# Four instead of six direct pairs in each FFN, and the activation differences formed on VectorE

## The edit

`DIRECT` goes from 6 to 4, so that each FFN has 18 frames. The four differences of the activations' halves move from GpSimd to VectorE (`t_difference`). The orders of ScalarE and VectorE in the direct stage are rewritten for the shorter stage.

```diff
--- before.py
+++ after.py
@@ -43,7 +43,7 @@
 assert sorted(sum(DOWN_TILES, [])) == list(range(FK)) and len(DOWN_PARTS) == SLOTS
 
 
-DIRECT = 6
+DIRECT = 4
 PAIRS = FK - DIRECT
 assert DIRECT % 2 == 0 and PAIRS % 2 == 0
 UP_GRANULES = 2 * DIRECT + SLOTS * PAIRS
@@ -722,27 +722,21 @@
                 direct_hi(r, 6)
                 silu(r, 1)
                 direct_hi(r, 7)
+                t_rounded(r, T_B11)
                 if r == 0:
                     act.wait_ge(row_ready, 1)
                     act.dma_start(bias_rows, bias_row[:, :]).then_inc(bias_stored, 16)
-                t_rounded(r, T_B11)
-                direct_hi(r, 8)
                 t_rounded(r, T_1)
                 t_rounded(r, T_B21)
-                direct_hi(r, 9)
+                silu(r, 2)
                 t_rounded(r, T_2)
-                silu(r, 2)
                 t_rounded(r, T_4)
-                direct_hi(r, 10)
                 t_rounded(r, T_3)
                 t_rounded(r, T_B22)
+                group_hi(r, 0, G0)
                 silu(r, 3)
-                direct_hi(r, 11)
-                group_hi(r, 0, G0)
-                silu(r, 4)
                 group_hi(r, 0, G1)
                 group_hi(r, 0, G2)
-                silu(r, 5)
 
             def t_rounded(r, t):
 
@@ -1136,43 +1130,37 @@
                 gate(r, 0)
                 up(r, 0)
                 gate(r, 1)
-                swish(r, 0)
-                direct_lo(r, 6)
-                up(r, 1)
                 for i in range(HK):
                     normed_h(nrm, i)
-                swish(r, 1)
-                direct_lo(r, 7)
+                swish(r, 0)
+                up(r, 1)
+                t_difference(r, 0)
                 for i in range(HK, DK):
                     normed_h(nrm, i)
-                direct_lo(r, 8)
+                direct_lo(r, 6)
+                t_difference(r, 1)
+                swish(r, 1)
+                t_rest(r, T_B11)
                 gate(r, 2)
+                t_difference(r, 2)
+                direct_lo(r, 7)
+                t_rest(r, T_2)
+                t_difference(r, 3)
+                t_rest(r, T_B21)
                 up(r, 2)
+                sums(r, 0)
                 swish(r, 2)
-                t_rest(r, T_B11)
-                t_rest(r, T_2)
-                direct_lo(r, 9)
-                gate(r, 3)
-                t_rest(r, T_B21)
-                up(r, 3)
-                direct_lo(r, 10)
-                swish(r, 3)
                 t_rest(r, T_4)
                 t_rest(r, T_1)
-                direct_lo(r, 11)
-                sums(r, 0)
-                gate(r, 4)
+                gate(r, 3)
+                group_lo(r, 0, G0)
                 t_rest(r, T_3)
-                group_lo(r, 0, G0)
-                up(r, 4)
-                swish(r, 4)
+                group_lo(r, 0, G1)
                 t_rest(r, T_B22)
-                group_lo(r, 0, G1)
-                gate(r, 5)
+                up(r, 3)
                 group_lo(r, 0, G2)
                 sums(r, 1)
-                up(r, 5)
-                swish(r, 5)
+                swish(r, 3)
 
             def normed_h(n, m):
 
@@ -1180,6 +1168,15 @@
                 dst = t_sum[:, left:right + 1:right - left, m % HK, :]
                 vec.scalar_tensor_tensor(out=dst, in0=halves(tile(xT, m)), scalar=gain(n, m), in1=halves(rstd[:, :]),
                                          op0=ALU.mult, op1=ALU.mult).then_inc(normed, 1)
+
+            def t_difference(r, i):
+
+                to, one, two = ((T_1, T_B12, T_B11), (T_2, T_B22, T_1), (T_4, T_B21, T_2), (T_3, T_B22, T_B12))[i]
+                dve.wait_ge(normed, 2 * HK * r + (HK if to == T_1 else 2 * HK))
+                if i in (1, 2):
+                    dve.wait_ge(t_formed, 4 * r + i)
+                vec.tensor_tensor(t_sum[:, to, :, :], t_sum[:, one, :, :], t_sum[:, two, :, :],
+                                  ALU.subtract).then_inc(t_formed, 1)
 
             def t_rest(r, t):
 
@@ -1536,13 +1533,6 @@
                                             ALU.pow).then_inc(rinv_ready, 1)
                 if n in (NORM_FFN1, NORM_FFN2):
                     r = 0 if n == NORM_FFN1 else 1
-                    for i, (to, one, two) in enumerate(((T_1, T_B12, T_B11), (T_2, T_B22, T_1), (T_4, T_B21, T_2),
-                                                        (T_3, T_B22, T_B12))):
-                        pool.wait_ge(normed, 2 * HK * r + (HK if to == T_1 else 2 * HK))
-                        if i in (1, 2):
-                            pool.wait_ge(t_formed, 4 * r + i)
-                        nc.gpsimd.tensor_tensor(t_sum[:, to, :, :], t_sum[:, one, :, :], t_sum[:, two, :, :],
-                                                ALU.subtract).then_inc(t_formed, 1)
                     for q in range(PAIRS):
                         blk = pair_raw[q % 2]
                         a12, a22 = blk[:, pair_slot(r, G1), 0:HK, :], blk[:, pair_slot(r, G1), HK:DK, :]
```

## What the kernel has to compute

```python
def _swiglu(h, w_up, w_down):
    gate, up = jnp.split(h @ w_up, 2, axis=-1)
    return (jax.nn.silu(gate) * up) @ w_down

x = x + 0.5 * _swiglu(_rms(x, g_ffn1[l]), w_up1[l], w_down1[l])
h = _rms(x, g_mix[l])
...                       # attention, Fourier branch, gates
x = x + (gate_a * y_a + gate_b * y_b) @ w_out[l]
x = x + 0.5 * _swiglu(_rms(x, g_ffn2[l]), w_up2[l], w_down2[l])
return _rms(x, g_final)
```

## The kernel as it stood

| what | value |
|---|---|
| time, median of 3 runs | 988.84 us (988.77 to 990.72) |
| profiled execution | 989.13 us, span 987.3 us |
| granted TensorE clock | 0.999 |
| TensorE busy | 977.3 us (99%) |
| VectorE busy | 680.8 us (69%) |
| ScalarE busy | 446.2 us (45%) |
| GpSimd busy | 184.5 us (19%) |
| chain that ended last | TensorE 98%, DMA 1%, issue 1% |

### One profiled run, no edit

One profiled execution on the slowest core, in us unless ns is written; L12 is line 12 of the kernel. 1 busy time (PEld: TensorE's weight loads), 2 busy tenths in 40 slices (PEclk: granted clock), 3 DMA queues, 4 the chain that ended last, 5 costly groups with the idle time before them and its releaser, 6 DMA issues.

```text
span 987.3 us, 16127 instructions
## 1 busy us (share of the span) xinstructions
PE 977.3 (99%) x5780; PEld 870.5 (88%) x5780; DVE 680.8 (69%) x935; ACT 446.2 (45%) x679; POOL 184.5 (19%) x108
## 2 busy tenths in 40 slices
PE   8999999999999999999999999999999999999997
PEld 7889999999888888888888888888999999988887
DVE  5897989999534346678884564479798989943322
ACT  6534444446323235458773343443354444642322
POOL 1332434340011010000000002242333434000101
PEclk9999999999999999999999999999999999999999
DMA  7513424223433364122123343331333332333222
GB/s 223 164 43 95 118 85 127 85 85 92 133 89 94 110 168 121 53 86 64 43 75 96 106 127 102 94 105 51 97 110 104 108 91 79 106 118 100 84 61 86
DMA packets 188711, 98.26 MB, mean 100 GB/s; under 512 B 13368, under 2 KB 186472, under 8 KB 188672
## 3 DMA queue, kind: packets, MB, share of 16 engines
q1 hardware_dynamic: 186736, 94.40, 32.9%
q10 hardware_dynamic: 1872, 3.32, 0.9%
q0 software_dynamic: 64, 0.03, 0.0%
HBM read 95.61 MB, written 2.11 MB: 99 GB/s over the span
## 4 chain that ended last, share of the span: by engine, by line
PE 98%; DMA 1%; issue 1%; POOL 0%; ACT 0%; POOLq 0%; ACTq 0%; DVE 0%
PE bank L1582 19%; PE bank L1583 19%; PE bank L1592 19%; PE bank L1686 11%; PE bank L1682 11%; PE bank L1680 11%; PE bank L1901 1%; PE bank L1802 1%; PE bank L1803 1%; PE bank L1807 1%; DMA onehot<-in_onehot_dram 1%; PE bank L1587 1%; PE bank L1889 0%; PE bank L1888 0%; PE bank L1919 0%
## 5 line engine op out<-in xcount | busy, mean ns | idle before, releaser
L614 ACT ACTIVATE w_hi<-raw 128x1024 fp32r<-128x1024 f32 (+2 forms) x202 | 181.5, 902 | 233.1 <-PE bank L1592 147.6
L1039 DVE TENSOR_TENSOR w_lo<-raw,w_hi 128x1024 fp32r<-128x1024 f32 (+2 forms) x138 | 147.8, 1074 | 138.2 <-ACT w_hi L614 136.6
L1682 PE MATMUL bank<-t_lo,w_hi 128*128 128x256 f32 x896 | 224.7, 283 | 0.0
L1680 PE MATMUL bank<-t_hi,w_hi 128*128 128x256 f32 x896 | 224.6, 283 | 0.0
L1682 PEld LDWEIGHTS bank<-t_lo,w_hi 128*128 128x128 f32 x896 | 172.0, 192 | 0.2
L1680 PEld LDWEIGHTS bank<-t_hi,w_hi 128*128 128x128 f32 x896 | 172.0, 192 | 0.2
L1686 PE MATMUL bank<-t_hi,w_lo 128*128 128x256 f32 x896 | 144.0, 283 | 0.0
L1582 PE MATMUL bank<-a_hi,w_hi 128*128 128x512 f32 (+1 forms) x374 | 140.1, 379 | 0.0
L1583 PE MATMUL bank<-a_lo,w_hi 128*128 128x512 f32 (+1 forms) x374 | 139.4, 377 | 0.0
L1531 POOL TENSOR_TENSOR ssum<-ssum,sq 128x512 f32<-128x512 f32 x20 | 30.6, 1530 | 498.9 <-ACT sq L651 498.9
L1686 PEld LDWEIGHTS bank<-t_hi,w_lo 128*128 128x128 f32 x896 | 123.6, 192 | 0.0
(11 more groups left out here) (246 smaller groups left out, 1478.8 us busy)
## 6 DMA issues: line engine op xcount, KB each, us to landing
raw<-in_w_down_dram SPq DMA_DIRECT2D x48, 384.0 KB, 3.0
raw_b<-in_w_up_dram SPq DMA_DIRECT2D x64, 256.0 KB, 3.6
raw<-in_w_up_dram SPq DMA_DIRECT2D x64, 256.0 KB, 3.5
raw<-in_w_up_dram SPq DMA_DIRECT2D x24, 512.0 KB, 3.8
raw<-in_w_in_dram SPq DMA_DIRECT2D x22, 512.0 KB, 3.7
raw<-in_w_down_dram SPq DMA_DIRECT2D x32, 128.0 KB, 2.2
raw<-in_w_out_dram SPq DMA_DIRECT2D x8, 512.0 KB, 3.4
x_rows<-in_x_dram SPq DMA_DIRECT2D x4, 512.0 KB, 7.0
```

The lines of the kernel that those rows point to most:

```text
L614: return nc.scalar.activation(dst, src, ACT.Copy, scale=scale)
L1039: vec.tensor_tensor(w_lo[:, s, 0:nk, :], raw[:, s, 0:nk, :], w_hi[:, s, 0:nk, :].bitcast(F32), ALU.subtract).then_inc(w_lo_ready, 1)
L1680: nc.tensor.matmul(out_ap, w_hi[:, slot, at_ + k, :], hi[:, k, :], start=first and k == 0, stop=False, skip_group_check=not first)
L1682: nc.tensor.matmul(out_ap, w_hi[:, slot, at_ + k, :], lo_[:, k, :], start=False, stop=False, skip_group_check=not first)
```

## On the chip

About level: a run takes 0.42% more time than it did.

The changed kernel takes 993.14 us (993.04 to 995.87, 6 runs) against 988.84 us: ratio 1.0042, 95% interval 1.0031 to 1.0053. It is slower by 4.3 us. The profiled execution spans 991.2 us where that of before spans 987.3 us.

What follows compares the result with a forecast made beforehand. The prediction took TensorE, busy 99% of the span, as the bound. Four pairs turned into frames save 3.4 us and gaps cost 1.6 us, so -1.8 us: 987.0 us, range 985.2 to 990.2.

Steps and rivals of the forecast that it cites:

- The saving: On TensorE, four direct pairs of 10.88 us become frames of 10.04 us: 4 x 0.84 = 3.4 us saved.
- The sum of VectorE's work: VectorE's passes between the factors (29.3 us) and the first frame's sixth product: 33.8 us, so through at about 63.1.
- the gap: TensorE waits about 0.8 us at the start of the frames, once in each FFN: 1.6 us added.
- VectorE's lag in the second frame: VectorE cannot make up its lag, the second frame also waits: 2.7 us lost per FFN, 991 us; slower had 0.12.
- the sharing: Before the first frame's sixth product, GpSimd's passes on the weight sums stretch VectorE's passes by 1 to 2 us.
- less contention gives back about what the differences cost VectorE: Taking the four differences off GpSimd gives back about as much contention as they cost VectorE, at 1.14 us a wide pass.

## Review

### Why the prediction was wrong

The main cause: with two direct pairs fewer in each FFN, VectorE's chain from the norm's factors to the second frame no longer finishes in TensorE's time, and TensorE waits 3.8 us at the start of the frames in each FFN, 7.6 us in all. The frames save 3.3 us. The difference, 4.3 us, is the measured slowdown (988.84 to 993.14 us). With four of VectorE's passes in each FFN cut short, TensorE loses only 1.73 us there and the kernel takes 987.28 us. Whether a better order of VectorE's passes would fit the shorter stage was not tried.

The saving was right. I took 10.88 us for a direct pair and 10.04 for a frame, 3.4 us for four. The kernel with the passes cut short would take 985.55 us without its 1.73 us of gaps: 3.3 us saved. The same 985.55 us plus the gaps gives the changed kernel's 993.14 us.

The sum of VectorE's work was right too. I had 33.8 us of passes from the factors to the first frame's sixth product. VectorE reached that point 35.7 us after the factors (28.99 to 64.66), 1.7 us of which were a wait.

The step that failed is the gap, which I put at 0.8 us in each FFN, once, at the first frame's sixth product. It measured 3.8 us, in four pieces. The piece at the sixth product came to 1.05 us, near my 0.8, but by luck: I had expected it from stretched passes, and no pass of VectorE's up to there was stretched. I had summed VectorE's passes as if nothing stood between them, and looked for one late product. Two things were missing. First, the relay inside the chain: VectorE's weight sums go to GpSimd for another sum, then to ScalarE for rounding, and come back to VectorE for the remainder. VectorE waited 1.68 us for it before the first frame and 1.94 us before the second. With that GpSimd sum of the first two frames formed by VectorE itself, the kernel took 990.09 us, 3.05 us less, with more work on VectorE; nearly all of the gain lay behind the second wait. Second, the lag goes on into the second frame: its first group came 0.9 us late, and so did the first frame's seventh product, which is issued behind the second frame's first two. That product waits for VectorE's reading of a bank (`c2`), and VectorE's program puts this reading behind the remainders of the second frame's first two groups, and so behind the second wait. The prediction had named VectorE's lag in the second frame as the way to a slower kernel, at 2.7 us lost in each FFN and 991 us, without the relay, and gave slower a chance of 0.12: too little.

I also had the sharing the wrong way round. I expected GpSimd to stretch VectorE's passes by 1 to 2 us. At this place in the changed kernel VectorE's passes kept their time (two wide ones in 2.35 us) and GpSimd's sum took 4.55 us instead of 1.68. The stretched pass was on the path all the same, through the relay. The Trainium skill, page "SBUF — State Buffer", section "Who interferes with whom", says that a VectorE instruction with two SBUF inputs and a GpSimd instruction that reads SBUF contend, and that issue order decides which of them blocks. The trace agrees that either side can pay: the GpSimd sum at 4.55 us here, the normalizations at 4.88 us for four beside GpSimd's difference in the kernel before. What decides it at this place stays open: with VectorE's passes cut short the same sum, again begun 0.16 us behind VectorE's second weight sum, took 1.68 us, and VectorE's passes beside it 5.1 us instead of 2.9.

The move of the differences to VectorE was not what cost time, and it gave nothing by itself. With six direct pairs and the differences on VectorE the kernel took 988.70 us, ratio 0.9999 (0.999 to 1.0009). I had said that less contention gives back about what the differences cost VectorE; with six pairs that held: the differences cost VectorE 4.6 us and its stretched passes became 5.0 us shorter. With four pairs the move is worth more: with the differences back on GpSimd the kernel took 1000.34 us, 7.2 us longer than on VectorE, because GpSimd's last three differences took 10.74 us and VectorE waited for them. About 2.7 us of the 7.2 came from the lower clock that TensorE was granted behind its longest wait.

### What to carry to other kernels

Where a stage of the bounding engine also hides the preparation of the next stage, shortening it moves that preparation onto the path: lay the preparing engine's whole program against the shorter stage, with every hand-over to another engine and back, and follow the lag until the bounding engine has gone a whole period (here a frame) without a wait. A sum of passes gives the time of the last pass only if nothing in between waits for another engine. Price the saving at the pace of steady rows (here 0.12 us for a matmul of 256 columns against 0.227 for 512), not by columns.

### What was not expected of the hardware

In the changed kernel GpSimd's sum of 128x512 float32 took 4.55 us while VectorE ran back to back beside it, and the next one, when VectorE had paused, 1.29 us. The long one ended 0.55 us after VectorE's last pass (54.79 to 55.34). It need not be so: with four of VectorE's passes cut short the same sum took 1.68 us beside a VectorE that did not pause either, and two of VectorE's remainders took 3.44 us instead of 2.35.

With four direct pairs and the differences on GpSimd, TensorE's 3.32 us wait in the first frame was followed by a lower clock. Busy time by stretch of that kernel (the granted clock is the third number from the end):

```profile
57.80:61.30 3.50, 0.26 (x3) 0.05 (x1) 3.50 (x5) 1.07 (x2) 0.00 (x0) 0.95 0.00 0
61.30:62.30 1.00, 0.92 (x4) 0.92 (x5) 1.00 (x2) 1.00 (x2) 0.00 (x0) 0.50 0.00 0
62.30:64.70 2.40, 2.40 (x15) 2.40 (x15) 2.40 (x4) 0.72 (x2) 0.00 (x0) 0.57 0.00 0
64.70:66.70 2.00, 2.00 (x19) 2.00 (x18) 2.00 (x4) 0.00 (x0) 0.00 (x0) 1.00 0.83 239
```

Behind the wait the granted clock is 0.50, the level of 1.2 GHz, and the matmuls start 0.21 us apart instead of 0.12 (8 of them from 62.40 to 64.11); at 64.70 it is back at 1.00. None of the changed kernel's four gaps, the longest 0.95 us, shows this: its stretch from 56.0 to 71.2 us has a granted clock of 1.00.
